# Turning 22 of 34 normalised input tiles by DMA instead of on TensorE, in a hybrid decoder layer on 8 cores

**Profiler page.** How to read it: one execution, slowest core, us unless ns; L and a number is a source line. 1 busy time by engine, 2 the same in 40 slices (tenths; PEclk the granted TensorE clock), 3 DMA queues, 4 the chain that set the end, 5 groups by cost and what they waited for, 6 DMA issues and landing times.

```text
span 1034.1 us, 17726 instructions; the slowest of 8 cores (1027.6 to 1034.1 us)
## 1 busy us (share of the span) xinstructions
PE 982.7 (95%) x5250; PEld 467.9 (45%) x5250; DVE 633.1 (61%) x1015; ACT 552.9 (53%) x779; POOL 208.1 (20%) x353
## 2 busy tenths in 40 slices
PE   3989999999999999999999989999999999999996
PEld 2444555455444445454334434444444444444442
DVE  2675456416532334596967854788656665688767
ACT  4645356566866767899993333333333333333552
POOL 2122025004210043201701642030303030100112
PEclk9999999999999999999999998999999999999999
DMA  8987244424322215623668999050505050300025
GB/s 279 326 234 251 84 142 117 122 61 146 106 63 77 52 44 119 126 65 103 128 159 198 162 120 112 1 82 1 82 1 82 0 83 0 42 1 21 22 82 224
DMA packets 77179, 106.50 MB, mean 103 GB/s; under 512 B 25600, under 2 KB 54912, under 8 KB 76544
## 3 DMA queue, kind: packets, MB, share of 16 engines
q1 hardware_dynamic: 38592, 79.56, 25.2%
q0 software_dynamic: 20736, 20.98, 14.5%
q10 hardware_dynamic: 17760, 4.84, 4.2%
HBM read 104.44 MB, written 17.63 MB: 118 GB/s over the span
## 4 chain that ended last, share of the span: by engine, by line
PE 84%; issue 4%; DVE 4%; ACT 3%; DMA 3%; ACTq 1%; POOL 1%; DVEq 0%; SPq 0%; POOLq 0%
PE ps_SA L824 11%; PE ps_JB L818 10%; PE ps_TB L818 10%; PE ps_SA L657 10%; PE ps_OJ L680 8%; PE ps_OJ L824 6%; PE ps_OJ L718 5%; PE ps_JB L718 5%; PE ps_SA L800 4%; PE ps_OJ L713 2%; PE ps_JB L713 2%; ACT sb_BIG L981 2%; PE ps_SA L880 2%; PE ps_JB L680 1%; PE ps_TB L691 1%
## 5 line engine op out<-in xcount | busy, mean ns | idle before, releaser
L981 ACT ACTIVATE sb_BIG<-ps_SA 128x1024 bf16<-128x1024 f32 (+1 forms) x288 | 278.0, 998 | 60.4 <-PE ps_SA L657 41.3
L657 PE MATMUL ps_SA<-sb_BIG 80*128 80x512 bf16 (+3 forms) x640 | 174.9, 354 | 8.6 <-ACT sb_BIG L981 7.0
L1019 ACT ACTIVATE sb_BIG<-ps_JB 128x512 f32<-128x512 f32 x64 | 38.2, 597 | 215.2 <-PE ps_JB L818 197.0
L680 PE MATMUL ps_OJ<-sb_BIG 128*128 128x512 bf16 (+3 forms) x512 | 134.4, 353 | 4.4 <-DVE sb_BIG L1325 4.1
L818 PE MATMUL ps_JB<-sb_BIG 128*128 128x512 bf16 x512 | 123.3, 384 | 5.9 <-ACT sb_BIG L1019 5.9
L818 PE MATMUL ps_TB<-sb_BIG 128*128 128x512 bf16 x512 | 123.1, 384 | 0.0
L824 PE MATMUL ps_SA<-sb_BIG 128*128 128x512 bf16 x516 | 118.2, 379 | 0.0
L657 PEld LDWEIGHTS ps_SA<-sb_BIG 80*128 80x128 bf16 x640 | 55.8, 98 | 78.6 <-issue 44.9
L818 PEld LDWEIGHTS ps_JB<-sb_BIG 128*128 128x128 bf16 x512 | 50.3, 99 | 68.0 <-issue 9.1
L818 PEld LDWEIGHTS ps_TB<-sb_BIG 128*128 128x128 bf16 x512 | 50.7, 99 | 62.6 <-issue 4.1
L824 PEld LDWEIGHTS ps_SA<-sb_BIG 128*128 128x128 bf16 x516 | 50.5, 98 | 60.9
(11 more groups left out here) (182 smaller groups left out, 1401.0 us busy)
## 6 DMA issues: line engine op xcount, KB each, us to landing
sb_BIG<-x_loc SPq DMA_DIRECT2D x48, 512.0 KB, 6.3
sb_BIG<-w_m POOLq DMA_DIRECT2D x128, 128.0 KB, 6.4
sb_BIG<-w_in SPq DMA_DIRECT2D x10, 1024.0 KB, 14.1
y<-sb_BIG SPq DMA_DIRECT2D x15, 512.0 KB, 2.7
sb_BIG<-r_scratch SPq DMA_DIRECT2D x16, 256.0 KB, 4.2
sb_BIG<-k_scratch SPq DMA_DIRECT2D x8, 512.0 KB, 5.2
k_scratch<-sb_BIG SPq DMA_DIRECT2D x24, 128.0 KB
sb_BIG<-k_scratch SPq DMA_DIRECT2D x8, 384.0 KB, 4.1
```

Source lines behind the costliest of these rows:

```text
L657: ins = pe.matmul(SA[wi % 2][:, col:col + w], lhsT=KA[0:80, n % 2, kt * 128:(kt + 1) * 128], rhs=QP[0:80, c % 2, h, q0:q0 + w], start=True ...
L680: ins = pe.matmul(ob[:, q0:q0 + w], lhsT=VF[:, v0:v0 + 128], rhs=PTb[:, wi % 3, col:col + w], start=(g == 0 and pi == 0), stop=(g == nu - ...
L981: a_exp.on(act.activation(out=PTb[:, wi % 3, 0:w], in_=SA[wi % 2][:, 0:w], func=AF.Exp, scale=0.125))
L1019: a_rl.on(act.activation(out=rl[:, u % 2, :], in_=(JB[1], TB)[u % 2][:], func=AF.Relu))
```

**Starting point.**

| | before |
|---|---|
| time, median of 3 | 1039.39 us |
| profiled execution: time, span of its slowest core | 1036.04 us, 1034.1 us |
| spans of the 8 cores | 1027.6 to 1034.1 us |
| PE busy | 982.7 us (95%) |
| DVE busy | 633.1 us (61%) |
| ACT busy | 552.9 us (53%) |
| DMA packets, moved | 77179, 106.50 MB |
| chain that ended last: PE, issue, DVE, ACT, DMA | 84%, 4%, 4%, 3%, 3% |

**Task.**

```
xn = rms_norm(x, g_mix_norm)                    # row by row
q, k, v, u = split(xn @ w_in, [512, 1024, 1536])  # w_in: 1024 x 2560
attn = moba_attention(rope(q), rope(k), v)      # 8 heads of 64, blocks of 256, top 3 past blocks and the own one
conv = swish(layer_norm(depthwise_conv31(a * sigmoid(g))))
h = x + concat(attn, conv) @ w_out
h = h + square(relu(rms_norm(h) @ w_mlp_in)) @ w_mlp_out
y = rms_norm(h)
```

**Patch.** Tiles 12 to 33 are turned by a transposing DMA that SP issues, out of `xn` straight into `xnT`. The transposes on TensorE and the copies of these tiles are gone. The DMA is issued one group after the tile is squared (the turn on TensorE stood one or two groups later). Scaling tile j now waits until the DMA of tile j - 2 has landed, and a projection waits for the DMAs of its tiles. The first four tiles of a stage are squared in groups 0, 0, 1, 1 and not 0, 1, 2, 3. Tiles 0 to 11 stay as they were.

```diff
+        d_xT = [sem("d_xT%d" % i) for i in range(2)]
...
             for n, j in enumerate(range(j0, min(j0 + 8, NT))):
 
-                g, lag = (n, 1) if n < 4 else (len(jobs) - 10 + 2 * (n - 4), 2)
+                g = n // 2 if n < 4 else len(jobs) - 10 + 2 * (n - 4)
                 G[g].append(("sq", j))
                 G[g + 1].append(("sc", j))
                 if x_next(j) is not None:
                     G[g + 2].append(("ldx", x_next(j)))
-                G[min(g + 1 + lag, len(jobs))].append(("tr", j))
+                G[g + 1].append(("xt", j))
...
                             if TILE[j] == (p, idx) and jk == "V" or TILE[j][0] == p and J == first_wide[p]:
-                                wait_read(pe, ("tr", j))
+                                if j < 12:
+                                    wait_read(pe, ("tr", j))
+                                else:
+                                    pe.wait_ge(d_xT[j % 2].h, 16 * ((j - 12) // 2 + 1))
...
                     dve.wait_ge(p_rs.h, j + 1)
-                    if j >= 2:
+                    if j >= 14:
+                        dve.wait_ge(d_xT[j % 2].h, 16 * ((j - 14) // 2 + 1))
+                    elif j >= 2:
                         dve.wait_ge(t_tr.h, j - 1)
...
-                        dve.wait_ge(t_tr.h, NT)
+                        dve.wait_ge(t_tr.h, 12)
+                        for s_ in range(2):
+                            dve.wait_ge(d_xT[s_].h, 16 * 11)
...
+                elif kind == "xt":
+                    j = item[1]
+                    p, i = TILE[j]
+                    sp.wait_ge(v_xn.h, j + 1)
+                    sp.wait_ge(t_proj.h, last_job[p - 2] + 1)
+                    d_xT[j % 2].on(sp.dma_start_transpose(out=xnT[:, p % 2, :, 128 * i:128 * (i + 1)], in_=xn[:, j % 2, :]), 16)
```

**Predicted.** The prediction took TensorE to bound the kernel where the change acts. From 1039.4 us, -9.9 us removed, +3 us for a wide job's wait and +2.5 us for late key loads made -4.4 us: about 1035 us, range 1026 to 1048.

**Outcome.** Run time went up by 1.5%.

The changed kernel takes 1055.54 us (median of 4 runs, 1051.01 to 1059.87) against 1040.6 us before (median of 4): 1.0148 times as long, 95% interval 1.0088 to 1.0207. It is slower by about 15 us, outside the predicted range. Times are medians of all runs of a kernel, ratios leave out those runs in which the cores of a die had a lower clock throughout and took longer.

A forecast was written before the change was run, and what follows sets the result against it.

The forecast's parts named there:

- the sum: Whole kernel: -9.9 us removed from TensorE, +3 us for a wide job's wait, +2.5 us for late key loads, giving -4.4 us.
- Removed, 9.9 us from TensorE: Turns of 22 tiles leave TensorE at 0.45 us each; all 9.9 us could arrive in the end time.
- Later stages have longer heads and groups, and there I expect nearly nothing.: Stages after the first: waits for landings and for key loads behind the turns cost nearly nothing.
- Landing, put at 7.7 us: A chunk's third and fourth own tiles: scaling waits for DMAs landing in 7.7 us; VectorE stands some 4 us three times.
- first wide job that waits for its fourth tile: First stage: fourth tile lands near 18 us after the first scaling, wanted after about 15; 3 us put there.
- Key loads late behind the turns on SP: Chunk 0: SP issues next head's keys behind eight turns of up to 1.6 us each; 2 to 3 us more on TensorE.
- strongest way to the other side: All through: 7.7 us landings delay scaling and key loads, 11 pairs cost 2 us each, 1051 us; slower by over 1%: 0.20.

**Why the prediction was wrong.**

The forecast was 1035 us, 1026 to 1048; the kernel takes 1055.54 us, 1.0148 (1.0088 to 1.0207) of before. The main cause is that a chunk's own four tiles are squared in two groups: in the third stage (tiles 28 to 31) this makes ScalarE stand 9.8 us for a load of x, and TensorE behind it. This mechanism was not in the sum at all.

- **Removed, 9.9 us from TensorE: right in size.** A turn was priced at 0.45 us from one start to the next. With idle time and lower clock taken off, TensorE's time in the part of the kernel that the change touches fell by 9.7 us (table below). In a kernel with only ten turns by DMA, spaced widest, the stretch from the gate of chunk 2 to that of chunk 3 (a gate is the matmul group that scores a chunk's queries against the means of the key blocks) shortened by 1.6 us for four tiles, 0.40 us each.
- **The failed step: "Later stages have longer heads and groups, and there I expect nearly nothing."** That is where most was lost. The change squares a chunk's own four tiles in groups 0, 0, 1, 1 (the squeeze). The prediction followed only VectorE's scaling through this. It did not ask when the x of these tiles is loaded. From tile 24 on three buffers hold x, so tile 31's load cannot leave before tile 28 is scaled; with both in one burst ScalarE, which also makes the exponentials, stood 9.80 us for the load and TensorE 10.20 us behind it. The stretch from the gate of chunk 2 to that of chunk 3 grew from 116.8 to 126.3 us. With the old spacing in that third stage alone, all else as changed, it was 115.5 us and the whole 1044.47 us (1.0046): this one placement is about 10.6 of the 15 us, the main cause. With the squeeze alone, and every turn left on TensorE, the kernel took 1059.34 us (1.0183), so the loss does not need the DMAs.
- **Landing, put at 7.7 us with VectorE standing 4 us three times: too dear on the whole.** The turns landed in 3.2 us in the middle (core 7; 3.2 to 3.9 us by core), though the third and fourth of the first burst took 6.9 and 7.9 us there. VectorE waited 6.9 to 10.9 us by core for them in all, and TensorE 0.2 us at most for a turn. The 7.7 us came from turns ahead of the MLP, beside the weight loads. The predicted 3 us for a first wide job that waits for its fourth tile are not there. With the old spacing and all turns by DMA they do appear, at 1.7 to 5.5 us by core: the squeeze helps the DMAs in exactly this, and hurts the squares.
- **Key loads late behind the turns on SP, put at 2 to 3 us in chunk 0: right in kind, too small.** From 80 to 240 us TensorE waited 0.7 to 1.1 us for them before and 3.3 to 8.6 us after; 0.8 to 6.0 us of that in chunk 0, the rest at the start of chunk 1, where nearly nothing was expected. The term took the 1.6 us of an issue; a pair of turns held the queue for 5.68 us ahead of one key load, and the longest single issue took 4.2 us. With the old spacing and ScalarE issuing the turns these waits were 0.7 to 3.8 us, against 6.5 to 9.7 us with SP issuing them, so most of them come from SP's queue. This does not show what they cost, for that kernel took 1069.05 us (1.0282) for the sake of other waits, ScalarE's own above all.
- **The clock was left out, and it is no small term: 7.3 us over four stretches (table below).** It fell during the 10.20 us of idleness and stayed low after it. Windows of the changed kernel, core 7; the number after POOL's is the granted clock:

```profile
283.40:295.60 12.20, 2.02 (x10) 0.70 (x9) 3.86 (x13) 2.40 (x6) 2.45 (x4) 0.74 0.65 153
295.60:299.00 3.40, 3.39 (x9) 1.20 (x10) 0.75 (x1) 2.32 (x3) 0.06 (x1) 0.50 0.34 66
299.00:303.00 4.00, 4.00 (x19) 1.78 (x18) 0.78 (x4) 2.01 (x3) 0.00 (x0) 0.95 0.94 244
```

  For 3.4 us TensorE ran at 0.50, that is 1.2 GHz and not 2.4, which loses about half of them, 1.7 us. The Trainium skill, "TensorE: Matmul & The Clock Gate", Part 1, names these two levels and ties the lower one to an idle TensorE; the trace agrees. From the first QK to the halo jobs core 7 fell to this level four times, each time in or right behind an idle time (2.9, 4.1, 2.7 and 10.2 us). Before the change seven of the eight cores did not fall there at all.

TensorE's time in the four stretches, medians over the cores, divides into the idle time, what the lower clock took while it worked (one minus the granted clock, times the time outside idleness), and the rest:

| from, to | idle, before and after | lower clock, before and after | rest, before and after |
|---|---|---|---|
| first QK, gate of chunk 1 | 2.9, 7.8 us | 0.0, 3.2 us | 38.7, 36.7 us |
| gate of chunk 1, of chunk 2 | 1.4, 5.2 us | 0.0, 1.7 us | 89.3, 85.8 us |
| gate of chunk 2, of chunk 3 | 1.5, 12.3 us | 0.0, 2.4 us | 115.2, 111.6 us |
| gate of chunk 3, halo jobs | 2.6, 2.9 us | 0.0, 0.0 us | 51.8, 51.2 us |

That is 19.8 us more idle time and 7.3 us of lower clock against 9.7 us less work: 17 us, where the four stretches grew by 16.5 us and the kernel by 15. The working time went as the sum had it; the waits and the clock behind them did not.

The prediction's strongest way to the other side ended at 1051 us, near what was measured, but by another mechanism: landings near 7.7 us all through, each of 11 pairs costing TensorE 2 us. The turns landed in 3.2 us in the middle, and the loss sits mostly in one place, so the nearness of that figure is luck.

The Trainium skill, "VectorE: DVE Perf Modes", rules for kernel authors, advises TensorE for a 128x128 transpose if PSUM will do as its destination, and the DMA otherwise. Here TensorE's turn does go through PSUM, and the ten DMA turns that were spaced widest gave 0.9979 (0.9956 to 1.0001): no gain that can be told from none, so the trace does not speak against it.

What stays open: from the first QK to the gate of chunk 1 the changed kernel lost 5.6 us (41.6 to 47.2 us), and what each cause there costs isn't settled. TensorE's idle time behind the exponentials is 3.6 to 6.8 us there by core (0.9 us before), with four squares in a row ahead of them, and behind the late key load 0 to 4.2 us; the two cores without such a wait took 46.1 and 43.8 us all the same. With the old spacing and all turns by DMA the first falls to 1.1 to 1.8 us, but key loads take 2.3 to 4.4 us and turns that haven't landed 1.3 to 3.0 us, and the stretch is 47.2 us again. The cores scatter there (43.8 to 50.4 us after the change, 44.5 to 53.6 us in a kernel that differs only in where the third stage's loads stand), and no run took one of the causes away without adding another wait.

**What to carry to other kernels.**

When work is drawn together in a fixed order, follow every chain that ends in it, the loads and the reuse of their buffers too, and not only the engine whose work moves: one square that waits for its load held ScalarE, which works in order, for 9.8 us and with it TensorE. Add to such a wait what the lower clock behind it costs: 7.3 us here over four stretches, beside 19.8 us of idle time. A DMA in place of engine work is not free on the queue that issues it: look what stands behind it there and how long that may wait. Price such a change stage by stage, since the same turn gave 0.40 us where heads were long and cost more than it gave where they were short.

**What was not expected of the hardware.**

- A transposing DMA of 128x1024 bf16 held its issuing queue for 1.2 us (1216 to 4248 ns over 22 of them on SP, core 7; 1232 to 3790 ns on ScalarE's, core 3), against 0.3 to 0.6 us for most plain loads on the same queue.
- The same DMA landed in 3.1 us at best, in the changed kernel's turns as in those ahead of the MLP. In the middle it took 3.2 us in the changed kernel (core 7), 7.7 us ahead of the MLP in the kernel before, and 6.2 us when ScalarE issued the 22 turns (core 3).
